# Value pages as 64 lines of two tokens, cleared weights on ScalarE and a moved normalisation in a decoder-step kernel

### What does this kernel compute?

```python
# sample tokens: values of 8 MLA heads (from the 128-wide latent) and 8 FoX heads (64 wide), from pages
p = jax.nn.softmax(s, axis=-1)
return jnp.einsum('bhqs,bshd->bqhd', p.astype(v.dtype), v)
...
# PEER, per block of 128 tokens: 8 heads x 16 experts a token
u = peer_u[expert]
act = jax.nn.gelu(jnp.einsum('thkd,td->thk', u, xb, preferred_element_type=jnp.float32), approximate=False)
return jnp.einsum('thk,thkd->td', (gate * act).astype(peer_v.dtype), peer_v[expert])
...
y = h + peer_ffn(rmsnorm(h, g_ffn), w_peer_q, peer_sub_keys, peer_u, peer_v)
```

### Which lines change?

A value page is loaded as 64 lines of two tokens (5120 bytes) instead of 128 lines of one (2560 bytes). Two pages, of an even and an odd sample token, share one plane of 128 partitions. The probabilities are turned in two steps, of even and of odd tokens, and ScalarE copies only each half's own heads into a weight tile that is zero elsewhere. Both kinds of pages now add into one bank of PSUM, and TensorE takes a tile of eight pages at once: it waits for both of its slots and frees both near the end. The zeroing of W32 goes from VectorE, behind block 0's dots, to ScalarE, ahead of its gelu. `norm2(3)` goes from the place before dot 99 of block 0 to behind that phase. Here is the whole diff.

```diff
--- before.py
+++ after.py
@@ -140,7 +140,7 @@
         kbuf = part(32, KU * 4 * 640).rearrange("p (i j n) -> p i j n", i=KU, j=4)
         sqd = part(72, 1024).rearrange("p (i n) -> p i n", i=2)
         squares = [part(72, 512), part(74, 512), part(144, 512), part(146, 512)]
-        pTd = part(76, 256).rearrange("p (i n) -> p i n", i=2)
+        pTd = [part(k, 256).rearrange("p (t n) -> p t n", t=2) for k in (76, 31)]
         dcon = part(77, E_END)
         qpz = part(82.625, 64).rearrange("p (i m) -> p i m", i=2)
         wkd = part(83, 512)
@@ -172,7 +172,7 @@
         wvs = part(28, 512)
         xs2 = part(16, D)[0:BD, :]
         selT = part(68, D)[0:BD, :].rearrange("p (t m) -> p t m", t=BD)
-        oY = part(89, 512)
+        own_heads = part(89, 512)
         w8 = part(30, 64)
         pself = part(86, P)[0:BD, :]
         LG = part(168, PAST)
@@ -319,6 +319,7 @@
         w_done = sem("w_done")
         w_ps = sem("w_ps")
         W_done = sem("W_done")
+        W_zeroed = sem("W_zeroed")
         y_done = sem("y_done")
         dm_done = sem("dm_done")
         s_mT = sem("s_mT")
@@ -501,20 +502,32 @@
             sp.dma_start(prow, page_rows).then_inc(dec_in, 16)
             sp.wait_ge(const2_in, 16 * 4)
 
+            def load_values(n):
+
+                i, half, slot = (n - NU) // 2, n % 2, n % KU
+                sp.wait_ge(k_used, n - KU + 1)
+                for j in range(2):
+                    for par in range(2):
+                        e = i * 8 + par * 4 + 2 * half + j
+                        pg = sp.value_load(ptab[0:1, e:e + 1], min_val=0, max_val=vn_pool.shape[0] - 1)
+                        sp.dma_start(kbuf[64 * par:64 * par + 64, slot, 2 * j:2 * j + 2, :]
+                                     .rearrange("p t n -> p (t n)"), vn_pool[bass.ds(pg, 1), :, :]
+                                     .rearrange("a (p t) n -> p (a t n)", t=2)).then_inc(k_in[slot], 16)
+
             def load_unit(n):
-
+                if n >= NU:
+                    load_values(n)
+                    return
                 i, par, slot = n // 2 % NPG, n % 2, n % KU
                 if n >= KU:
                     sp.wait_ge(k_used, n - KU + 1)
                 for j in range(4):
                     e = i * 8 + par * 4 + j
                     pg = sp.value_load(ptab[0:1, e:e + 1], min_val=0, max_val=kt_pool.shape[0] - 1)
-                    src = kt_pool if n < NU else vn_pool
-                    sp.dma_start(kbuf[:, slot, j, :], src[bass.ds(pg, 1), :, :]
+                    sp.dma_start(kbuf[:, slot, j, :], kt_pool[bass.ds(pg, 1), :, :]
                                  .rearrange("a p n -> p (a n)")).then_inc(k_in[slot], 16)
-                    if n < NU:
-                        sp.dma_start(kpb[32 * j:32 * j + RP, slot, :], kpe_pool[bass.ds(pg, 1), :, :]
-                                     .rearrange("a p n -> p (a n)")).then_inc(k_in[slot], 16)
+                    sp.dma_start(kpb[32 * j:32 * j + RP, slot, :], kpe_pool[bass.ds(pg, 1), :, :]
+                                 .rearrange("a p n -> p (a n)")).then_inc(k_in[slot], 16)
 
             for n in range(NU + 2):
                 load_unit(n)
@@ -925,9 +938,22 @@
                     act.wait_ge(pd_ps, s + 2)
                     if s >= 2:
                         act.wait_ge(k_used, NU + 2 * s - 2)
-                    nc.scalar.activation(pTd[:, s % 2, :], ps[:, 2 + s % 2, 0:P], ACT.Copy).then_inc(pd_done, 1)
+                    for par in range(2):
+                        own = slice(16 * par, 16 * par + 16)
+                        last = nc.scalar.activation(
+                            pTd[s % 2][64 * par:64 * par + 64].rearrange("p t (j r) -> p (t j) r", j=4)[:, :, own],
+                            ps[0:64, 2 + s % 2, 0:2 * P].rearrange("p (x r) -> p x r", r=32)[:, :, own], ACT.Copy)
+                    last.then_inc(pd_done, 1)
+
+            def zero_W():
+
+                act.wait_ge(op_ps, NB)
+                nc.scalar.activation(W32[:, :, :, :].rearrange("p j c m -> p (j c m)"),
+                                     con[:, C_MASK:C_MASK + 1].to_broadcast([P, 4 * 32 * 32]),
+                                     ACT.Copy).then_inc(W_zeroed, 1)
 
             route_copies(1)
+            zero_W()
             gelu(0)
             load_h(0)
             gate_exp(1)
@@ -1397,16 +1423,16 @@
                     V_.tensor_tensor_reduce(rows, rows, x, 1.0, 0.0, ALU.mult, ALU.add,
                                             acc[:, k:k + 1]).then_inc(u_used, 1)
 
-            def u_phase(b, between, first=0, last=None):
+            def u_phase(b, between, first=0):
                 u_dots(b, first, SLOTS, between)
-                if last:
-                    last()
                 dve.wait_ge(gates_done, b + 1)
                 dve.wait_ge(gelu_done, b + 1)
                 V_.tensor_tensor(acc[:, :], acc[:, :], gate[:, b % 2, :], ALU.mult).then_inc(w_done, 1)
                 dve.wait_ge(w_ps, b + 1)
                 if b:
                     dve.wait_ge(v_used, P * b)
+                else:
+                    dve.wait_ge(W_zeroed, 1)
                 V_.tensor_copy(Wd, ps[:, 7, 0:P].rearrange("p (j c) -> p j c", j=4)).then_inc(W_done, 1)
 
             def add_y(b):
@@ -1416,10 +1442,6 @@
                     last = V_.tensor_tensor(hb[:, i * 512:(i + 1) * 512], ps[:, i, :],
                                             hb[:, i * 512:(i + 1) * 512], ALU.add)
                 last.then_inc(y_done, 1)
-
-            def zero_W():
-                dve.wait_ge(op_ps, NB)
-                step(V_.memset(W32[:, :, :, :].rearrange("p j c m -> p (j c m)"), 0.0))
 
             def combine_chunk(c):
 
@@ -1444,6 +1466,9 @@
 
             def soften_1():
                 dve.wait_ge(chunk_done, NCH)
+                for i in range(2):
+                    V_.memset(pTd[i], 0.0)
+                V_.tensor_tensor(own_heads, dcon[:, E_VE:E_VE + 512], dcon[:, E_VE + 512:E_VE + 1024], ALU.add)
                 step(V_.tensor_tensor_reduce(SA, SA, LG, 1.0, -3e38, ALU.subtract, ALU.max, dsm[:, 38:39]))
                 step(V_.tensor_tensor(dsm[:, 38:39], dsm[:, 38:39], dsm[:, 37:38], ALU.add))
                 step(V_.tensor_tensor(dsm[:, 38:39], dsm[:, 38:39], dsm[:, 32:33], ALU.max))
@@ -1456,8 +1481,6 @@
                                  ALU.mult).then_inc(dq_done, 1)
                 step(V_.tensor_tensor(dsm[:, 39:40], dsm[:, 36:37], dsm[:, 35:36], ALU.add))
                 step(V_.reciprocal(dsm[:, 40:41], dsm[:, 39:40]))
-                V_.tensor_tensor(dsm[:, 41:42], dsm[:, 40:41], dcon[:, E_PAR:E_PAR + 1], ALU.mult)
-                step(V_.tensor_tensor(dsm[:, 42:43], dsm[:, 40:41], dcon[:, E_PAR + 1:E_PAR + 2], ALU.mult))
                 dve.wait_ge(pd_ps, 1)
                 V_.tensor_copy(pself, ps[0:BD, 2, 256:384]).then_inc(dq_done, 1)
 
@@ -1540,9 +1563,9 @@
             top_experts(0, 6, 2, top_done, lambda: norm2(2))
             open_gates(0)
 
-            beside_dots = {95: [lambda: add_x(3)], 97: [lambda: h_mean(3)], 99: [lambda: norm2(3)],
-                           112: [lambda: finish_gates(0)], 119: [lambda: copy_idxT(0)]}
-            u_phase(0, beside_dots, 81, zero_W)
+            beside_dots = {95: [lambda: add_x(3)], 97: [lambda: h_mean(3)], 112: [lambda: finish_gates(0)], 119: [lambda: copy_idxT(0)]}
+            u_phase(0, beside_dots, 81)
+            norm2(3)
 
             top_subkeys_of(1)
             top_experts(1)
@@ -1568,12 +1591,8 @@
             u_phase(3, {8: [lambda: add_y(2)], 16: [lambda: copy_idxT(3)], 32: [lambda: finish_gates(3)]})
 
             dve.wait_ge(k_used, 4 * NPG)
-            step(V_.scalar_tensor_tensor(oX, ps[:, 4, :], dsm[:, 41:42], dcon[:, E_VE:E_VE + 512], ALU.mult, ALU.mult))
-            step(V_.scalar_tensor_tensor(oY, ps[:, 5, :], dsm[:, 42:43], dcon[:, E_VE + 512:E_VE + 1024],
-                                         ALU.mult, ALU.mult))
-            V_.tensor_tensor(oX, oX, oY, ALU.add)
-            step(V_.tensor_scalar(oL, ps[:, 6, 0:P], dsm[:, 41:42], None, ALU.mult))
-            V_.scalar_tensor_tensor(oL, ps[:, 6, P:2 * P], dsm[:, 42:43], oL, ALU.mult, ALU.add).then_inc(oL_done, 1)
+            V_.scalar_tensor_tensor(oX, ps[:, 4, :], dsm[:, 40:41], own_heads, ALU.mult, ALU.mult)
+            V_.tensor_scalar(oL, ps[:, 6, 0:P], dsm[:, 40:41], None, ALU.mult).then_inc(oL_done, 1)
             dve.wait_ge(d_ps, 3)
             V_.tensor_copy(mxs[0:BD, 0:512], ps[0:BD, 3, :])
             V_.tensor_copy(mxs[0:BD, 512:1024], ps[0:BD, 2, :]).then_inc(dm_done, 1)
@@ -2061,7 +2080,9 @@
             def turn_probabilities(s):
                 if s >= 2:
                     pe.wait_ge(pd_done, s - 1)
-                T_.transpose(ps[:, 2 + s % 2, 0:P], SA[:, s * P:(s + 1) * P], ident).then_inc(pd_ps, 1)
+                for t in range(2):
+                    last = T_.transpose(ps[0:64, 2 + s % 2, t * P:(t + 1) * P], SA[:, s * P + t:(s + 1) * P:2], ident)
```

(57 more changed lines are left out.)

### What did one profiled run look like?

How to read it: one execution, slowest core, us unless ns; L and a number is a source line. 1 busy time by engine, 2 the same in 40 slices (tenths; PEclk the granted TensorE clock), 3 DMA queues, 4 the chain that set the end, 5 groups by cost and what they waited for, 6 DMA issues and landing times.

```text
span 2264.8 us, 32056 instructions
## 1 busy us (share of the span) xinstructions
PE 1695.9 (75%) x11231; PEld 718.4 (32%) x11231; DVE 1124.6 (50%) x2718; ACT 370.0 (16%) x791; POOL 1244.0 (55%) x1076
## 2 busy tenths in 40 slices
PE   8999898784788677799999777786666132337888
PEld 2455775440113343433334334321111000001212
DVE  2543698999305676391006676770000465550362
ACT  1222243310000122322123222210000000000000
POOL 0000074577777778566568788665233444574765
PEclk9999998897999888899999888898887555558999
DMA  5005395999999999999999999999999999999998
GB/s 228 23 21 187 119 370 197 337 390 357 384 404 385 361 383 399 391 380 400 400 399 391 398 399 399 399 367 383 401 401 401 409 404 404 404 375 381 361 339 331
DMA packets 258555, 784.77 MB, mean 347 GB/s; under 512 B 36593, under 2 KB 45450, under 8 KB 254938
## 3 DMA queue, kind: packets, MB, share of 16 engines
q0 software_dynamic: 150784, 547.43, 62.7%
q1 hardware_dynamic: 106442, 231.08, 27.3%
q10 hardware_dynamic: 1168, 4.23, 0.5%
HBM read 775.80 MB, written 6.81 MB: 346 GB/s over the span
## 4 chain that ended last, share of the span: by engine, by line
DMA 32%; PE 18%; SPq 15%; POOL 8%; issue 8%; DVE 5%; ACT 1%; POOLq 0%; DVEq 0%; ACTq 0%
DMA arena<-peer_v,idxT 17%; DMA arena<-peer_u,eidx 8%; POOL arena L554 8%; SPq L516 6%; PE ps L1955 6%; SPq L513 5%; DMA arena<-vn_pool 5%; SPq L511 4%; PE ps L2017 3%; PE ps L1882 2%; DVE arena L1397 2%; DMA arena<-kpe_pool 2%; PE ps L1757 1%; PE ps L2003 1%; PE ps L2223 1%
## 5 line engine op out<-in xcount | busy, mean ns | idle before, releaser
L554 POOL DMA_INDIRECT arena<-peer_u,eidx x512 | 672.7, 1314 | 601.3 <-PE ps L1871 276.4
L1397 DVE CUSTOM_DVE_ANT_0 arena<-arena 128x1024 f32<-128x1024 f32 x512 | 619.4, 1224 | 684.3 <-DMA arena<-peer_u,eidx 682.4
L554 POOL DMA_INDIRECT arena<-peer_v,idxT x512 | 519.0, 1014 | 385.6 <-PE ps L1955 304.5
L1955 PE MATMUL ps<-arena 128*32 128x512 f32 x2048 | 550.5, 642 | 102.1 <-DMA arena<-peer_v,idxT 98.9
L2017 PE MATMUL ps<-arena 128*128 128x512 f32 x512 | 291.1, 696 | 82.7 <-DMA arena<-kpe_pool 80.8
L2086 PE MATMUL ps<-arena 128*32 128x512 f32 x512 | 105.2, 894 | 261.6 <-DMA arena<-vn_pool 261.6
L1955 PEld LDWEIGHTS ps<-arena 128*32 128x32 f32 x2048 | 103.9, 114 | 424.4 <-DMA arena<-peer_v,idxT 346.3
L917 ACT ACTIVATE arena<-ps 128x512 f32<-128x512 f32 x256 | 152.8, 597 | 514.4 <-PE ps L2017 514.3
L1642 PE MATMUL ps<-arena 128*128 128x512 f32 (+3 forms) x400 | 171.4, 583 | 0.7 <-DMA arena<-w_in 0.7
L2017 PEld LDWEIGHTS ps<-arena 128*128 128x128 f32 x512 | 96.0, 208 | 206.6 <-issue 114.4
L2086 PEld LDWEIGHTS ps<-arena 128*32 128x32 f32 x512 | 13.2, 128 | 291.9 <-DMA arena<-vn_pool 147.4
(11 more groups left out here) (313 smaller groups left out, 1546.0 us busy)
## 6 DMA issues: line engine op xcount, KB each, us to landing
arena<-kt_pool SPq DMA_DIRECT2D x256, 320.0 KB
arena<-vn_pool SPq DMA_DIRECT2D x256, 320.0 KB
arena<-w_q SPq DMA_DIRECT2D x16, 1024.0 KB, 21.4
arena<-w_in SPq DMA_DIRECT2D x8, 1236.0 KB, 16.1
arena<-w_o SPq DMA_DIRECT2D x16, 512.0 KB, 7.6
arena<-w_q SPq DMA_DIRECT2D x4, 2048.0 KB, 11.2
arena<-peer_u,eidx POOLq DMA_INDIRECT x512
arena<-peer_v,idxT POOLq DMA_INDIRECT x512
```

The source lines that it names most:

```text
L554: pool.indirect_dma_start(ring[:, q % RING, :], None, table, bass.IndirectOffsetOnAxis(ap=index, axis=0)).then_inc(g[q % RING], 16)
L1397: V_.tensor_tensor_reduce(rows, rows, x, 1.0, 0.0, ALU.mult, ALU.add, acc[:, k:k + 1]).then_inc(u_used, 1)
L1955: return T_.matmul(ps[32 * j:32 * j + 32, i, :], W32[:, j, c, :], ring[:, q % RING, 512 * i:512 * i + 512], start=(c == 0), stop=(c == 31) ...
```

### How long did it take before?

| | |
|---|---|
| time, median of 3 runs (lowest to highest) | 2271.97 us (2267.14 to 2279.06) |
| profiled execution: its own time, its span | 2266.61 us, 2264.8 us |
| busy: PE, DVE, ACT, POOL | 75%, 50%, 16%, 55% |
| moved by DMA | 784.77 MB, mean 347 GB/s |
| GpSimd's gathers (software queue): packets, MB, share of 16 engines | 150784, 547.43, 62.7% |
| hardware queue q1: packets, MB, share of 16 engines | 106442, 231.08, 27.3% |
| chain that ended last, by engine | DMA 32%, PE 18%, SPq 15%, POOL 8%, issue 8%, DVE 5% |
| wide value matmul (line 2086) | x512, 105.2 us busy, 894 ns each; 261.6 us idle before it, for vn_pool |

### Did it help?

Slower: a run takes 9.1% more time than it did.

The kernel with the change takes 2483.33 us, median of ten runs (2467.65 to 2495.27), against 2274.68 us for the kernel before beside it: a ratio of 1.0914, 95% interval 1.0884 to 1.0943. It is 9% slower, far outside the forecast range.

A forecast was written before the change was run, and what follows sets the result against it. From about 500 us on the kernel was taken as bound by its DMA, at 404 to 407 GB/s. The terms -2 +8 -10 -3.5 -2 summed to about -9 us, giving 2263 us, range 2242 to 2290 us.

The forecast's parts named there:

- the pages' bytes, matmuls and slots stay: Value stage: bytes, eight wide and eight narrow matmuls per tile and four page slots unchanged; TensorE, 26 us busy in 100, has room.
- an unchanged 404 GB/s: Value pages beside block 3's expert rows: DMA rate stays; pages get about 225 GB/s, ending some 70 us before the dots.
- gathers that keep their slow pace behind the pages: Block 3's last dots: GpSimd's gathers stay 2.1 us apart, some 50 rows lose 0.7 us each, near 2300 us; slower 0.22.
- the two queues take turns by line: Value pages beside block 3's gathers: bytes shared nearly as 4096 to 2560; longer page lines slow dots to 2.9 us a row.
- block 3's dots then end later: End of block 3's dots: after the pages they catch up alone at 1.4 us a row, ending about 8 us later.
- the sample weights leave those spread values: Block 3's spread values: 6.8 MB of weights load earlier, so the 22 us DMA wait mostly goes, some 10 us saved.
- the memset leaves the chain: Block 0, between last dot and spread values: the 3.48 us memset is hidden on ScalarE, -3.5 us.
- The 1 us each for the normalisation and the shorter combination: Moving the normalisation saves perhaps 1 us, the shorter combination of the sample heads 1 us; together -2 us.
- longer lines give little: Value stage: 2560-byte lines cost hardly more per byte than 4096-byte rows, so doubling gives only about 0.7%, 2 us.

### Why was the prediction wrong?

The forecast was 2263 us: the DMA moves the same bytes at the same 404 GB/s, only in another order. The kernel took 2483 us.

**The main cause.** Each value page is loaded into one half of the partitions, and while such loads run, everything the DMA moves is slowed: the rate in the value stretch falls from about 404 to 258-285 GB/s with the DMA engines still busy all the time. With the same 64 lines of 5120 bytes sent to every second partition instead of to the lower or upper 64, and nothing else altered, the kernel took 2263.05 us, with 410 to 412 GB/s. With the half kept and the lines cut to 2560 bytes the kernel took 2443.16 us, against 2275.06 us with such lines over all partitions. (The kernels at 2263.05 and 2275.06 us are probes for time only: their values meet other tokens' probabilities.) So the destination's range costs some 220 us with the long lines and some 168 us with the short ones; neither long lines by themselves nor the taking of whole tiles makes the kernel slow.

**The step that failed.** The forecast held that the pages' bytes, matmuls and slots stay, priced the new lines at -2 us for their length, and shared an unchanged 404 GB/s between the queues, 225 of it for the pages. The rate did not stay. The diff said that two pages share one plane of 128 partitions; the forecast priced the line's length and put its destination at nothing. The measured price of that destination is some 220 us. The rows that were read did not hold it: there, pages and expert rows each filled all 128 partitions. The forecast gave slower a chance of 0.22, for another reason: gathers that keep their slow pace behind the pages. That did not happen: once the pages and the weights behind them were through, block 3's dots came 1.4 us apart in the kernel as changed, and 1.3 us apart with the lines over every second partition.

The Trainium skill, in "SBUF — State Buffer", section "Door 1: The DMA port swizzle (why `[64,N]` ≈ `[32,N]`)", states that partitions 0 to 63 are reached by only half of the sixteen SBUF ports and 64 to 127 by the other half. It names the rival that the forecast lacked. The runs agree with it: the slow loads are those that keep to one half, and every second partition over the whole range is fast. Which port a line took, no run here shows.

**The other steps**, seen in the kernel with the lines over every second partition, where the DMA keeps its rate. It is set against the kernel that differs from it by the load alone, with the lines of before over all partitions (2275.06 us); each reading is from one profile.

- That the two queues take turns by line held: 2.9 us a slot of the ring were forecast beside the long lines, and a refill of eight slots every 22 us gives 2.8; it was 2.1 before.
- That block 3's dots then end later held in its direction, but its 8 us were too few: their spread values open 13.8 us later (2043.3 against 2029.5 us). The forecast let the dots catch up at 1.4 us each right behind the pages; but the sample weights load there first, and beside them a dot came every 2.6 to 3.8 us.
- That the sample weights leave those spread values held, and the 10 us were too few as well: that stretch is 15.3 us shorter (217.5 against 232.8 us). In a stretch bound by the DMA the weights' 6.8 MB are moved, not saved: the two readings leave 1.5 us.
- That the memset leaves the chain held: 3.5 us were forecast, and from the last dot of block 0 to the opening of its spread values it is 3.9 us less. What this is worth in time is near the noise: with the memset and the normalisation moved alone the kernel took 2269.92 us, 0.9984 of before (0.9968 to 1.0000). The 1 us each for the normalisation and the shorter combination were not seen by themselves.
- That longer lines give little held: 0.7% in rate was forecast, about 2% came (412 against 404 GB/s). With the lines of before the rest of the change took as long as the kernel before.

The kernel with spread lines came out 12 us below the kernel before, near the forecast's 9, but that is in part luck: two terms of the sum were too small, in opposite directions, and in the profiles the spans differ by only 4.0 us (2260.8 against 2264.8). In the change as made the falling rate outweighs all of them by far.

### What carries over to other kernels?

When a load is reshaped, look at where it lands before counting its lines: loads into the lower or the upper 64 partitions cost this kernel some 220 us, and they slow the other queue too. Other ranges of 64 neighbouring partitions were not tried. A DMA share near 1 says that transfers are under way, not that they run at full rate: here it was 1.03 at 404 GB/s and at 258, so read the GB/s beside it. If lines are to be made longer, keep them spread over the whole range of partitions, as the probe at 2263 us does, and expect little from it: 2560 bytes a line already reached 404 GB/s. A kernel with such lines that also lays out the probabilities to match was not run.

### What did the runs show of the hardware?

The slowdown was not confined to the loads into the half. While they ran, one DMA engine moved 16.8 GB/s for the queue with the pages and 16.6 GB/s for the gathers, whose rows still filled all 128 partitions; before the change it was 24.0 and 25.0, and with the lines over every second partition 25.4 and 25.0. So a load aimed at half of the partitions holds up the queue beside it on the same engines.

The Trainium skill, in "DMA: Bandwidth & Descriptors", section "Back-pressure in remote DMA", says of transfers between cores that "stalled writes stall the source SDMA engine's other queues too". The gathers' loss from 25.0 to 16.6 GB/s looks like the same thing within one core; that writes stalled is not shown by any row here.

How much of the DMA a queue got depended on the length of its lines. A gather of 128 expert rows of 4096 bytes took 2.1 us beside page lines of 2560 bytes and 2.8 us beside page lines of 5120, 2.6 us beside weight lines of 4096 and 3.8 us beside weight lines of 8192, all at some 400 GB/s and more. This is what turns by line give, one line of each queue at a time. The packet counts say the same: with half of the partitions and short lines, where the rate was 305 GB/s, each queue moved 14391 packets in 280 us.
